# Experts taken in pairs through gather, scatter and table product, job numbers fetched ahead, and unread products between router and first expert

## What was changed

- Two experts make a pair: one gather of 128 whole rows, one scatter and one table row set (columns of two experts in one product); down products of a pair run together.
- The buffers of rows go from four of half rows to two of whole rows.
- The loads are reordered: gate and up parts after each expert, down parts after each pair. A job's gate and up part and its down part are separate loads.
- Numbers of jobs are fetched in the second pair's step, their rows in the fifth's; in the job loop the next ones are fetched ahead of the scatter. The rows come back on two queues, and the rows for `hbuf` go out from SyncE one tile at a time.
- `spin` issues products that nobody reads, and one unread exponential goes ahead of the router's.

```diff
-NSLOT, NROW = 5, 4
+NSLOT, NPAIR = 5, 8
...
+        def rows_back(eng, layer, h):
+            zr = zbuf[layer].rearrange("(r t h) d -> t r h d", r=2, h=2)
+            for i, n in enumerate(TOK):
+                eng.dma_start(zin[0:n, i, :, h * 512:(h + 1) * 512], zr[i * P:i * P + n, :, h, :])\
+                    .then_inc(s[f"z_in{h}"], 16)
...
-                for e in range(NSLOT, NE):
-
-                    sp.wait_ge(s["gu_mm"], layer * NE + e - NSLOT + 1)
-                    gate_up_dma(e, layer)
-                    sp.wait_ge(s["dn_mm"], layer * NE + e - NSLOT + 1)
-                    down_dma(e, layer)
+                for i, n in enumerate(TOK):
+                    sp.wait_ge(s["ht_evac"], 6 * layer + 2 * i + 2)
+                    sp.dma_start(hrows(layer)[i * P:i * P + n, :], htok[0:n, i, :]).then_inc(s["hbuf_out"], 16)
+                for e in range(NE - NSLOT):
+
+                    sp.wait_ge(s["gu_mm"], layer * NE + e + 1)
+                    gate_up_dma(e + NSLOT, layer)
+                    if e % 2:
+                        sp.wait_ge(s["dn_mm"], layer * NPAIR + e // 2 + 1)
+                        for e2 in (e - 1, e):
+                            down_dma(e2 + NSLOT, layer)
+                sp.wait_ge(s["dn_mm"], layer * NPAIR + (NE - NSLOT) // 2 + 1)
+                down_dma(NE - 1, layer)
...
                         for b in range(2):
-                            sp.wait_ge(s["dn_mm"], layer * NE + JSLOT[b] + NSLOT * (USES[JSLOT[b]] - 1) + 1)
-                            ej = sp.value_load(JI[layer][0:1, bass.ds(j * 2 + b, 1)], min_val=0, max_val=NE - 1)
-                            expert_dma(JSLOT[b], ej, layer, s[f"o_in{b}"])
+                            last = JSLOT[b] + NSLOT * (USES[JSLOT[b]] - 1)
+                            sp.wait_ge(s["gu_mm"], layer * NE + last + 1)
+                            ej.append(sp.value_load(JI[layer][0:1, bass.ds(j * 2 + b, 1)], min_val=0, max_val=NE - 1))
+                            expert_dma(JSLOT[b], ej[b], layer, slice(0, WCOL), s[f"o_in{b}"])
+                        for b in range(2):
+                            last = JSLOT[b] + NSLOT * (USES[JSLOT[b]] - 1)
+                            sp.wait_ge(s["dn_mm"], layer * NPAIR + last // 2 + 1)
+                            expert_dma(JSLOT[b], ej[b], layer, slice(WCOL, ECOL), s[f"o_in{b + 2}"])
...
+            def spin(bank, n):
+
+                for _ in range(n):
+                    mm(ps[:, bank, 0:T], ident, con[:, 0:T], start=True, stop=True)
...
+                spin(6, 6)
                 for k in range(KT):
...
+                spin(0, 8)
                 pe.wait_ge(s["mask_ready"], layer + 1)
...
                 pe.wait_ge(s["ht_evac"], 6 * (layer + 1))
+                spin(2, 4)
...
                 def tables(g):
                     pe.wait_ge(s["sel_ready"], 4 * layer + g + 1)
-                    for e4 in range(4):
-                        e = 4 * g + e4
+                    if g == 3:
+
+                        pe.wait_ge(s["ent_ready"], layer + 1)
+                    for q in range(2):
+                        pair = 2 * g + q
                         for i, n in enumerate(TOK):
-                            for r in HALF:
-                                last = mm(ps[r, 6 + g % 2, 4 * e:4 * e + 3], sel[0:n, i, e4, :],
-                                          val[0:n, i, e, :], start=i == 0, stop=i == 2)
+                            at = (i * 4 + 2 * q) * C
+                            v6 = (i * NE + 2 * pair) * 3
+                            last = mm(ps[:, 6 + g % 2, 8 * pair:8 * pair + 6], SEL[g % 2][0:n, at:at + 2 * C],
+                                      VAL[0:n, v6:v6 + 6], start=i == 0, stop=i == 2)
...
+                spin(2, 3)
                 step_t(0)
                 for e in range(NE):
-                    if e + 1 < NE:
-                        step_t(e + 1)
                     step_u(e)
                     if e < 2:
                         tables(2 + e)
                     if e:
-                        step_d(e - 1)
-                    step_h(e)
-                step_d(NE - 1)
+                        step_h(e - 1)
+                    if e % 2 == 0:
+                        if e + 2 < NE:
+                            step_t(e // 2 + 1)
+                        if e:
+                            step_d(e // 2 - 1)
+                step_h(NE - 1)
+                step_d(NPAIR - 1)
...
+                def fetch(p):
+                    pool.wait_ge(s["tbl_ready"], 4 * layer + p // 2 + 1)
+                    if p >= 2:
+                        pool.wait_ge(s["xt_mm"], 2 * (p0 + p - 1))
+                    gather(xsel[p % 2], hrows(layer), TBL[:, 4 * p:4 * p + 1], T - 1, s[f"gath{p % 2}"])
...
-                for e in range(NE):
-                    if e == 2:
+                for p in range(NPAIR):
+                    if p + 2 < NPAIR:
+                        fetch(p + 2)
+                    send(p)
+                    if p == 1:
                         pool.wait_ge(s["tbl_scat"], 96 * (layer + 1))
-                        pool.wait_ge(s["tbl_ready"], 4 * layer + 4)
                         pool.wait_ge(s["jobs_ready"], layer + 1)
                         np_, base = further(pool, layer)
-                        fetch_jobs(0, base)
...
-                    send(e)
+                        job_numbers(0)
+                    if p == 4:
+                        job_rows(base)
                 with pool.If(np_ > 0):
                     with pool.Fori(0, np_) as j:
                         n = base + j
+
+                        for b in range(2):
+                            pool.wait_ge(s[f"o_gath{b}"], n * 16 + 16 * (layer + 1))
+                            constant(pool)
+                            Pl.tensor_copy(IDXS[b][:], IDXJ[b][:]).then_inc(s["o_idx"], 1)
+                        pool.wait_ge(s["o_idx"], n * 2 + 2)
+                        pool.wait_ge(s["o_xt_mm"], n * 2 + 2)
+                        job_numbers(j + 1)
+                        job_rows(n + 1)
                         for b in range(2):
                             pool.wait_ge(s["o_ydve"], n * 2 + b + 1 + AHEAD)
                             constant(pool)
-                            scatter(yselJ[b], IDXJ[b][:, 1:2], s["o_scat"])
+                            scatter(yselJ[b], zbuf[layer], IDXS[b][:, 1:2], 4 * T - 1, s["o_scat"])
                         pool.wait_ge(s["o_scat"], n * 32 + 32)
                         pool.sem_inc(s["o_free"], 1)
-                        fetch_jobs(j + 1, n + 1)
```

More of the change, by code:

```diff
@@ L258, in build @@
         SLOT = sb("SLOT", [P, NTT * 2], I32)
-        TBL = sb("TBL", [P, NE * 4], I32)
-        IDXJ = [sb(f"IDXJ{b}", [P, 4], I32) for b in range(2)]
+        TBL = sb("TBL", [P, NPAIR * 4], I32)
+        IDXJ, IDXS = ([sb(f"IDX{x}{b}", [P, 4], I32) for b in range(2)] for x in "JS")
         JI = [sb(f"JI{i}", [1, 28], I32) for i in range(2)]
@@ L300, in build @@
         c8 = con[:, cs + 52:cs + 60]
-        slots1, tok2 = con[:, CO_SEL:CO_SEL + C], con[:, CO_SEL + C:CO_SEL + C + NTT]
+        slots1, tok1 = con[:, CO_SEL:CO_SEL + C], con[:, CO_SEL + C:CO_SEL + C + NTT]
         norow = con[:, CO_SEL + C + NTT:CO_SEL + C + NTT + 1]
@@ L403, in build @@
         at = [2 * ACOL]
-        xselT = [take(512) for _ in range(2)]
         at_rows = at[0]
         htok = take(3 * D).rearrange("p (i d) -> p i d", i=3)
-        xsel = [cut(at_rows + n * 512, 512) for n in range(NROW)]
-        ysel = [take(512) for _ in range(NROW)]
+        xsel = [cut(at_rows + n * D, D) for n in range(2)]
+        xselT = [cut(at_rows + 2 * D, D), take(D)]
+        ysel = [take(D) for _ in range(2)]
         hsil, hid, hidT = ([take(P) for _ in range(2)] for _ in range(3))
@@ L448, in build @@
             lg_mm lg_act lg_t ht_mm ht_evac hbuf_out rt_exp_in rt_exp_out mask_ready pos_mm
-            jobs_ready ent_ready tbl_fill tbl_scat sel_ready sel_mm tbl_ready cnt_mm e_in0 e_in1 e_in2 e_in3 e_in4 e_dn0 e_dn1 e_dn2 e_dn3 e_dn4 gath0 gath1 gath2 gath3 xt_mm gu_mm silu_done
-            xt_act hid_ready ht2_mm ht2_ready dn_mm y_dve z_scat0 z_scat1 z_scat2 z_scat3 o_in0 o_in1 oidx o_gath0 o_gath1 o_xt_mm o_xta o_gu o_silu o_hid o_ht_mm o_ht o_dn
+            jobs_ready ent_ready tbl_fill tbl_scat sel_ready sel_mm tbl_ready cnt_mm e_in0 e_in1 e_in2 e_in3 e_in4 e_dn0 e_dn1 e_dn2 e_dn3 e_dn4 gath0 gath1 xt_mm gu_mm silu_done
+            xt_act hid_ready ht2_mm ht2_ready dn_mm y_dve z_scat0 z_scat1 o_in0 o_in1 o_in2 o_in3 oidx o_idx o_gath0 o_gath1 o_xt_mm o_xta o_gu o_silu o_hid o_ht_mm o_ht o_dn
             o_ydve o_scat o_over z_in0 z_in1 zsum zt_mm zt_free
@@ L464, in constant, with hrows @@
             eng.sem_inc(s["passed"], 1)
+        def hrows(layer):
+            return hbuf[layer].rearrange("(t h) d -> t (h d)", h=2)
+        def rows_back(eng, layer, h):
[3 more added lines that the diff above has]
+                    .then_inc(s[f"z_in{h}"], 16)
```

(168 more changed lines are left out.)

2 lines of the change are left out of this document (removed).

## What the kernel has to compute

```python
def _hmoe(h, rg_w, rg_b, re_w, re_b, wg, wu, wd):
    ...
    gsel = jnp.argmax(gl, -1)
    ...
    top_v, top_i = lax.top_k(el_sel, TOP_K_INNER)
    top_w = jax.nn.softmax(top_v, -1) * gprob
    eid = gsel[:, None] * EXP_PER_GROUP + top_i
    comb = jnp.sum(jax.nn.one_hot(eid, N_EXPERTS, dtype=F32) * top_w[..., None], 1)
    hid = jax.nn.silu(jnp.einsum('nd,edf->nef', xf, wg)) * jnp.einsum('nd,edf->nef', xf, wu)
    hid = hid * comb[:, :, None].astype(hid.dtype)
    return jnp.einsum('nef,efd->nd', hid, wd).reshape(bsz, t, d)
```

## Baseline

| | |
|---|---|
| median of 3 runs | 1085.12 us (1078.11 to 1088.73) |
| profiled execution | 1084.17 us, span 1082.5 us |
| mean granted TensorE clock | 0.897 |
| PE busy | 887.7 us (82%) |
| DVE, ACT, POOL busy | 329.5, 231.9, 182.1 us |
| DMA | 230.46 MB, mean 213 GB/s |
| chain that ended last | PE 64%, DMA 21%, DVE 5%, issue 5%, ACT 3% |

### One profiled run, no edit

How to read it: one execution, slowest core, us unless ns; L and a number is a source line. 1 busy time by engine, 2 the same in 40 slices (tenths; PEclk the granted TensorE clock), 3 DMA queues, 4 the chain that set the end, 5 groups by cost and what they waited for, 6 DMA issues and landing times.

```text
span 1082.5 us, 19274 instructions
## 1 busy us (share of the span) xinstructions
PE 887.7 (82%) x8306; PEld 597.8 (55%) x8306; DVE 329.5 (30%) x833; ACT 231.9 (21%) x519; POOL 182.1 (17%) x228
## 2 busy tenths in 40 slices
PE   2799999899885877989872799898889778989734
PEld 0477667789774546645431467454467556545312
DVE  0522333445334544211113301232211533111134
ACT  0311225233212232011100323222222221111003
POOL 0100003010100042443103200000000334431132
PEclk9899989999997886899995799999889968999865
DMA  9742222230447531599946845455727713999631
GB/s 385 298 156 78 77 78 89 104 136 5 168 157 308 212 153 65 193 416 419 429 206 210 369 157 188 167 210 218 274 119 295 292 58 132 422 415 426 282 104 44
DMA packets 28996, 230.46 MB, mean 213 GB/s; under 512 B 7216, under 2 KB 7632, under 8 KB 14288
## 3 DMA queue, kind: packets, MB, share of 16 engines
q1 hardware_dynamic: 16704, 203.95, 46.7%
q0 software_dynamic: 8576, 15.83, 4.1%
q10 hardware_dynamic: 3632, 9.47, 2.6%
HBM read 223.21 MB, written 16.32 MB: 221 GB/s over the span
## 4 chain that ended last, share of the span: by engine, by line
PE 64%; DMA 21%; DVE 5%; issue 5%; ACT 3%; POOL 1%; POOLq 1%; SPq 0%; ACTq 0%; DVEq 0%
PE ps L605 21%; PE ps L939 9%; DMA arena<-in_w 7%; PE ps L731 5%; DMA arena<-in_experts 5%; PE ps L626 4%; PE ps L592 3%; PE ps L950 3%; PE ps L738 3%; DMA IDXJ<-tbl 3%; PE ps L918 2%; DMA arena<-hbuf,TBL 2%; PE ps L1071 2%; DMA ring<-in_w 2%; PE ps L877 1%
## 5 line engine op out<-in xcount | busy, mean ns | idle before, releaser
L605 PE MATMUL ps<-arena,ring 128*128 128x288 f32 x896 | 231.3, 420 | 15.2 <-ACT arena L1892 6.0
L605 PEld LDWEIGHTS ps<-arena,ring 128*128 128x128 f32 x896 | 172.9, 196 | 74.4 <-issue 20.7
L939 PE MATMUL ps<-arena 128*64 128x256 f32 x960 | 127.4, 421 | 16.0 <-DMA arena<-in_experts 12.5
L939 PEld LDWEIGHTS ps<-arena 128*64 128x64 f32 x960 | 75.8, 151 | 60.7 <-issue 29.6
L592 PE MATMUL ps<-con,arena 128*128 128x128 f32 (+3 forms) x398 | 71.7, 310 | 38.8 <-DVEq L1657 26.6
L592 PEld LDWEIGHTS ps<-con,arena 128*128 128x128 f32 (+3 forms) x398 | 49.4, 152 | 88.5 <-issue 47.6
L626 PE MATMUL ps<-arena,csil 128*32 128x512 f32 x256 | 39.1, 739 | 34.8 <-DMA arena<-in_w 34.8
L731 PE MATMUL ps<-arena 64*64 64x64 f32 x1888 | 63.6, 221 | 4.4 <-issue 3.5
L731 PEld LDWEIGHTS ps<-arena 64*64 64x64 f32 x1888 | 60.4, 137 | 10.0 <-issue 8.2
L1602 DVE TENSOR_TENSOR arena<-arena,ps 128x128 f32<-128x128 f32 x36 | 10.3, 287 | 157.4 <-ACT arena L1922 149.1
L950 PE MATMUL ps<-arena 128*64 128x512 f32 x240 | 56.5, 594 | 1.6 <-DVE arena L1605 1.6
(11 more groups left out here) (294 smaller groups left out, 1151.1 us busy)
## 6 DMA issues: line engine op xcount, KB each, us to landing
arena<-in_experts SPq DMA_DIRECT2D x26, 2048.0 KB
ring<-in_w SPq DMA_DIRECT2D x24, 2048.0 KB, 8.2
arena<-in_w SPq DMA_DIRECT2D x16, 2048.0 KB, 13.5
arena<-in_experts SPq DMA_DIRECT2D x26, 1024.0 KB
ring<-in_experts SPq DMA_DIRECT2D x6, 2048.0 KB
arena<-in_experts SPq DMA_DIRECT2D x4, 3072.0 KB, 26.1
ring<-in_experts SPq DMA_DIRECT2D x6, 1024.0 KB
arena<-zbuf ACTq DMA_DIRECT2D x8, 512.0 KB, 5.6
```

Source lines behind the costliest of these rows:

```text
L605: last = mm(ps[:, tile % 4, 0:T], wslot[j][:, k, o * P:(o + 1) * P], rhs_at(k), start=k == 0, stop=k == KT - 1)
L939: last = mm(ps[64 * j:64 * j + 64, 2 + b, 0:256], xselT[b][:, o:o + C], ewgu[slot][:, k, j * 256:(j + 1) * 256], start=k == 0, stop=k == K ...
```

## On the chip

The edit cost 8.1% of the run time.

The changed kernel takes 1173.26 us (median of 10 runs, 1165.92 to 1178.24) against 1085.59 us of the kernel before (10 runs): ratio 1.0807, 95% interval 1.0775 to 1.084, so 88 us slower. The forecast was 1039 us.

What follows compares the result with a forecast made beforehand. The prediction took the weight stream at 420 GB/s, not TensorE, to bound the expert stages. Per stage 12 (start) + 5 + 6 (end) = 23 us, twice 46: 1085 - 46 = 1039 us, range 1015 to 1065.

Steps and rivals of the forecast that it cites:

- that the stream of weights stays the bound: Expert stages: DMA moves 420 GB/s without a gap from about 455 us; 13 x 3.146 MB take 97 us, hiding the stall.
- The strongest way to the other side: Expert stages: two row buffers, gathers under saturated stream, 16 pairs wait 5 us more; 80 us added, about 1119; slower 0.06.
- a gather of 6.20 us "alone": Rows gather before the change: said to take 6.20 us even alone, so double rows under the saturated stream come slower.
- Start: Front of each expert stage: first products end 7 us earlier, second load queues no longer; stream ends 12 us earlier.
- End: After each stage's stream: gate and up products run under last load, 5 us; useless next fetch leaves path, 6 us.
- Second stage taken as equal: Second expert stage: assumed to save the same 23 us as the first, 46 us for both.

## Afterwards

### Why the forecast of a faster kernel was wrong

**The main cause.** The change ties the gather of each pair to the scatter of an earlier one. With two row buffers, GpSimd issues the gather of pair p+3 behind the scatter of pair p; the scatter needs pair p's down products; TensorE does these only after it has turned the rows of pair p+2; and those rows come with the gather before. It is a closed loop: gather 9.4 to 16.0 us, turning 2.0, down products 4.1 to 5.7, weighting 1.4, GpSimd the rest, on average 27.2 us for a pair, where the weights of a pair need 15 us. TensorE waits 103.9 us for these gathers, in ten waits over both stages. With nothing changed but the gather issued ahead of the scatter (further on: with the gather ahead, the loop open), the kernel takes 1064.0 instead of 1173.3 us, and that wait falls to 0.6 us. Loosening the loop on TensorE instead (down products ahead of the turning) gives 1093.8 us. The wait lengthens the loop besides: while TensorE waits for rows, its granted clock falls to 0.50 (470:480), the level of 1.2 GHz, and the turning and the down products that follow take 2.0 and 5.1 us; with the gather ahead the clock there is 1.00 and they take 1.1 and 3.6 us.

**The step that failed: that the stream of weights stays the bound.** The forecast read, rightly, that DMA moves 420 GB/s without a gap before the change, and priced only its start and its end. In its sum the wait for gathered rows stood at nothing: it did not follow what lets the next gather go out once rows are fetched two pairs ahead instead of six experts. After the change DMA moves 254 GB/s between 440 and 585 us: down loads wait for down products (245.8 us on SyncE's queue in both stages), and those for the gather. With the gather ahead that wait is 119.0 us, and DMA moves 422 GB/s between 455 and 545 us.

**The strongest way to the other side** named two buffers and gathers under the stream, at 5 us for each of 16 pairs, 1119 us. That gathers land late under the weights, that TensorE waits for them and that slots come free later held; cause and size did not. Two buffers are enough (the 1064 us were had with the same two), the order of issue is what failed, and TensorE waited some 10 us ten times (103.9 / 10). The forecast called a gather of 6.20 us "alone", which the trace does not bear out: at 585.46 us, when it was issued, SyncE had sent a load of 2 MB at 583.01, and DMA moved 299 GB/s until the gather landed. In the loop a gather takes 12.7 to 16.0 us when it is issued just after four weight loads of 6.3 MB together.

**Start, forecast 12 us for a stage: 8.5, once the loop is open.** Counted from the landmark (the VectorE instruction on `lnw` that every layer norm has), the first expert's products end after 34.0 us instead of 39.3 (5 us, 7 forecast). The table products became a quarter as many (12 records for 48) and not half. With the gather ahead, the second load that refills a slot no longer waits for the first down product, as forecast: it goes out 41.7 us after the landmark instead of 55.5. The stream ends at about 550 us (108 GB/s in 549:550, 11 in 550:552), 152.3 us after the landmark; before, the last load landed at 558.1, 160.8 us after it.

**End, forecast 11 us: 9.0.** From the end of the stream to the next norm's landmark it is 38.8 us with the gather ahead and 47.8 before. The gate and up products of the jobs do run under the stream (543.5 to 550.7 us), and from its end to the landing of the jobs' scatter it is 10.3 us instead of 14.5: 4 us, 5 forecast. From there to the landmark it is 28.6 instead of 33.3 us: 5 us, 6 forecast; the rows' way back (10 us) takes a good part of what the next fetch left free. With the next fetch put back behind the scatter, in the changed kernel, the time was 1178.5 us against 1173.3, a difference that is not clear of the noise.

**Second stage taken as equal.** With the gather ahead the stages are 17.5 and 12.0 us shorter than before, where 23 each was forecast. The attention part between them is 10.6 us longer (264.3 against 253.7 us), and 9.1 of these are one stretch in which the same 121 products of TensorE took 23.2 us at a granted clock of 0.56 (695:718) instead of 14.1 us at 1.00 before (712:726). Without the unread products the part, with the same instructions, took 256.6 us; so this is not a fixed price of the change, and why the clock stayed low there is open. In all, the change with its loop open comes to 1064 us, some 2% faster than before, and not to 1039 us; how its parts share that gain was not tried.

**A gap that repeats, and a gather beside the weights.** TensorE's gap of 10 us repeats ten times, and goes with the same buffers and another order. The Trainium skill, page "Perfetto Trace Analysis", section "Optimization Strategy", says that a gap which repeats on the engine that should be busy can mean too few buffers; here the measurement decides against that first guess, and for the page's advice in the same section to look up which instruction will release the wait. A gather of at most 0.5 MB, issued behind 6.3 MB of weights on another queue, landed after 16.0 us, when both were done (388 GB/s in 460:476). The Trainium skill, page "DMA: Bandwidth & Descriptors", section "Queues, rings and completion order", says that each DMA engine goes round between the queues packet by packet. If that gave both queues equal bytes, which the page does not say, the gather would have landed early; this trace shows that it did not, and not why.

### What to carry to other kernels

When buffers become fewer and work is taken in larger pieces, write down for every fetch which instruction lets it be issued, and follow that back on each engine in program order: if the path comes back to the fetch before, the sum of that loop is the least time of a step, whatever the bandwidth says. Put a fetch ahead of a store on a queue that does both, and consumers of data that is already there ahead of those that wait for new data. A latency is to be read under the load that it will meet.

### What the runs showed of the hardware

A gather of up to 128 rows of 4 KB took 3.37 us where DMA moved 40 GB/s (second stage, changed kernel). Behind four weight loads (6.3 MB) it took 11.4 to 16.0 us in the two stages of that kernel, and behind three 8.6 and 9.4 us; how many rows each gather moved is not shown. Products that nobody reads kept the granted clock of 420:430 at 0.83 instead of 0.50 (the level of 1.2 GHz), shortened the first expert by 1.6 us, and made no difference to the whole time that the runs could show. The same 121 products took 14.1 us at a granted clock of 1.00 and 23.2 us at 0.56.
